# Loads of background builds issued two to three steps ahead, short-conv input tracked by sixths, closing norms moved into the next stage

**Profile.** How to read it: one execution, slowest core, us unless ns; L and a number is a source line. 1 busy time by engine, 2 the same in 40 slices (tenths; PEclk the granted TensorE clock), 3 DMA queues, 4 the chain that set the end, 5 groups by cost and what they waited for, 6 DMA issues and landing times.

```text
span 5628.8 us, 98387 instructions; the slowest of 8 cores (5590.5 to 5628.8 us)
## 1 busy us (share of the span) xinstructions
PE 5157.0 (92%) x35040; PEld 3437.8 (61%) x35040; DVE 2620.5 (47%) x3770; ACT 1675.4 (30%) x3146; POOL 1935.7 (34%) x1792
## 2 busy tenths in 40 slices
PE   5799999679999999999999995956999999999997
PEld 2466665446666666666676763733666666666665
DVE  3433323477777777200124232346777777721112
ACT  2111111135555555100022311303555555520000
POOL 0000002257777777211100101014777777731111
PEclk8899999889999999999999997977999999999998
DMA  6133316657665544746553534354875323275764
GB/s 157 31 60 57 61 51 215 202 104 115 124 110 106 110 99 98 257 172 223 194 174 129 194 126 140 113 175 101 119 120 96 68 61 67 59 251 179 265 222 160
DMA packets 201428, 754.91 MB, mean 134 GB/s; under 512 B 21872, under 2 KB 68464, under 8 KB 167664
## 3 DMA queue, kind: packets, MB, share of 16 engines
q0 software_dynamic: 31744, 197.15, 21.8%
q1 hardware_dynamic: 142416, 318.67, 17.1%
q10 hardware_dynamic: 26784, 232.80, 12.0%
HBM read 821.04 MB, written 204.32 MB: 182 GB/s over the span
## 4 chain that ended last, share of the span: by engine, by line
PE 59%; DVE 12%; DMA 10%; POOL 8%; issue 7%; ACT 2%; SPq 1%; DVEq 0%; POOLq 0%; ACTq 0%
PE ps L222 59%; DMA xl<-xs 7%; POOL X L242 4%; DVE Tg L245 4%; DVE wA L242 3%; POOL mo L242 3%; DMA wB<-f_up 1%; POOL s L242 1%; DMA xw<-xh 1%; DVE xb L242 1%; DVE h L242 1%; ACT Tg L239 1%; ACT s L239 1%; DVE ht L245 1%; DVE h L245 1%
## 5 line engine op out<-in xcount | busy, mean ns | idle before, releaser
L222 PE MATMUL ps<-h,wA 128*128 128x344 bf16 x14784 | 2210.7, 311 | 107.8 <-ACT s L239 70.5
L222 PEld LDWEIGHTS ps<-h,wA 128*128 128x128 bf16 x14784 | 1440.2, 98 | 879.5 <-issue 174.0
L222 PE MATMUL ps<-mB,wD 128*128 128x342 bf16 x8360 | 1214.9, 308 | 2.4 <-DMA wD<-wdn 2.4
L242 POOL TENSOR_TENSOR acc<-acc,sq 128x684 f32<-128x684 f32 (+5 forms) x180 | 293.3, 1629 | 2273.4 <-ACT sq L239 2273.4
L222 PEld LDWEIGHTS ps<-mB,wD 128*128 128x128 bf16 x8360 | 817.9, 98 | 399.6 <-issue 4.3
L222 PE MATMUL ps<-hA,wa 128*128 128x343 bf16 (+2 forms) x4560 | 693.5, 316 | 54.7 <-DVE hA L245 54.7
L222 PEld LDWEIGHTS ps<-hA,wa 128*128 128x128 bf16 x4560 | 451.9, 99 | 294.4 <-issue 60.3
L242 POOL TENSOR_TENSOR X<-X,c 128x344 f32<-128x344 f32 x528 | 540.8, 1024 | 116.1 <-POOL X L242 95.5
L239 ACT ACTIVATE sq<-xb 128x684 f32<-128x684 f32 (+5 forms) x165 | 127.6, 773 | 1459.1 <-DVE xb L242 1425.7
L242 DVE TENSOR_TENSOR xb<-xb,ps 128x684 f32<-128x684 f32 (+6 forms) x272 | 165.8, 614 | 752.9 <-PE ps L222 558.5
L245 DVE SCALAR_TENSOR_TENSOR Ta<-ps,cst,Ta 128x684 f32<-128x684 f32 x528 | 478.2, 926 | 48.5 <-ACT Ta L239 18.6
(11 more groups left out here) (74 smaller groups left out, 3606.3 us busy)
## 6 DMA issues: line engine op xcount, KB each, us to landing
wD<-wdn ACTq DMA_DIRECT2D x96, 1408.0 KB, 7.6
wb<-wb ACTq DMA_DIRECT2D x72, 1024.0 KB, 5.9
mq<-mo SPq DMA_DIRECT2D x264, 171.0 KB, 6.2
wA<-f_up POOLq DMA_DIRECT2D x88, 512.0 KB, 6.5
wB<-f_up POOLq DMA_DIRECT2D x88, 512.0 KB, 8.7
wdn<-f_dn POOLq DMA_DIRECT2D x32, 1408.0 KB, 21.2
mB<-mq SPq DMA_DIRECT2D x24, 1197.0 KB, 13.3
xl<-xs SPq DMA_DIRECT2D x80, 343.0 KB, 4.5
```

The costliest lines, as they stand in the source:

```text
L222: ins = e.matmul(bk(bank, col0, col0 + n), l, r, start=(start and i == 0), stop=(stop and i == m - 1), skip_group_check=not start)
L242: S.op(eng, lambda e: e.tensor_tensor(out=out, in0=a, in1=b, op=op), reads=reads, writes=writes)
```

**Old kernel.**

| | us |
|---|---|
| median of 3 runs | 5623.03 (5619.26 to 6380.89) |
| profiled execution, its own time | 5630.44 |
| span of the profiled core (slowest of 8) | 5628.8 |
| TensorE busy | 5157.0 |
| VectorE busy | 2620.5 |
| GpSimd busy | 1935.7 |
| ScalarE busy | 1675.4 |
| chain that ended last: TensorE / VectorE / DMA / GpSimd | 59% / 12% / 10% / 8% |

**Reference program.**

```python
def reference(x, ...):
    for i in range(DEPTH):                      # 2 layers
        h = rmsnorm(x, a_norm or b_norm)
        x = x + (short_conv_mixer(h) if i == 0 else spatial_gating_mixer(h))
        x = x + conv_ffn(rmsnorm(x, f_norm[i]), ...)
    return rmsnorm(x, final_norm)

def short_conv_mixer(h, w_in, w_conv, w_out):   # mixer A
    gb, gc, xs = jnp.split(h @ w_in, 3, axis=-1)
    return (gb * causal_dwconv3(gc * xs, w_conv)) @ w_out

def spatial_gating_mixer(h, w_in, v_norm, w_s, b_s, w_out):   # mixer B
    u, v = jnp.split(gelu(h @ w_in), 2, axis=-1)
    v = rmsnorm(v, v_norm)                      # then 128x128 causal mixing of positions, 8 groups
    return (u * (mixed(w_s, v) + b_s)) @ w_out

def conv_ffn(h, w_up, conv_w, conv_b, w_down):
    g, a = jnp.split(causal_dwconv3(h @ w_up, conv_w) + conv_b, 2, axis=-1)
    return (silu(g) * a) @ w_down
```

**Change tried.**

- `hAk` gives keys by the six windows AX in place of the 342-element keys.
- The first loads: the weights wa1 wait for the first sixth of x in place of wa0; wa2 waits for wa1 and now also for the second sixth of x. The product order of the first windows changes: unit (0, 0), then unit (1, 0) between the norm steps of the second sixth, then (0, 1), (1, 1), (2, 0), (2, 1), then windows 2 to 5.
- `ahead` splits a build into a load step and a work step: the first step of the queue issues `depth` loads, and each work step issues the load that lies `depth` further. Depth is 2 (3 for the third tile of an FFN input, which borrows Tg buffers) in `h_build`, and the number of buffers (2 or 3) in `b_h`; xl gets one buffer more in both, and two in place of one for the first hB. The buffers Tg and their keys are widened to 688 columns for it (cut from the diff, as is the argument `last` of `proj` at its calls).
- The norm of the last tile of a stage (`stat_fin`) is not issued at the stage's end: in the FFN it comes after the third product of the first set, in mixer B after its first product. The final stage keeps it where it was.

```diff
@@ -317,7 +317,7 @@
         wload[j] = s
 
     def hAk(c, t0, t1):
-        return hA.k(c * L + t0, c * L + t1)
+        return [(hA.id, c * 6 + w) for w, (a, b) in enumerate(AX) if a < t1 and t0 < b]
 
     def a_norm(w):
 
@@ -357,6 +357,18 @@
 
     bg = deque()
 
+    def ahead(loads, works, depth):
+
+        def first():
+            for f in loads[:depth]:
+                f()
+
+        def step(i):
+            works[i]()
+            if i + depth < len(loads):
+                loads[i + depth]()
+        return [first] + [lambda i=i: step(i) for i in range(len(works))]
+
     def pump(n):
         while n > 0 and bg:
             bg.popleft()()
@@ -369,7 +381,7 @@
         n2 = n + 2
         c0 = t0 - 2
         p, wi = w // 2, w % 2
-        if wi == 0:
+        if (p, j) not in ytile:
             ytile[p, j] = M.new("y", Y0 + p * YT + j * YS, 2 * n, BF16, n)
         bks = [nbank() for _ in range(3)]
         bgb, bgc, bxs = bks
@@ -381,7 +393,6 @@
                     S.op("pe", lambda e, part=part, b=b, kk=kk: e.matmul(
                         bk(b, 0, n2), s[:, (part * 16 + kk) * 128:(part * 16 + kk + 1) * 128], hA[:, kk * L + c0:kk * L + c0 + n2],
                         start=(kk == 0), stop=(kk == NCH - 1)), reads=s.k(0, 1) + hAk(kk, c0, c0 + n2), writes=[pk(b)])
-            each(0)
         else:
             for part in (2, 1, 0):
                 b = bks[part]
@@ -407,36 +418,35 @@
         n = AX[w][1] - AX[w][0]
         return [k for g in range(4) for k in xw[w, g].k(0, 4 * n)]
     a_xload(1, xk(0))
-    load_wa(1, wload[0].k(0, 1))
+    load_wa(1, xk(0))
     a_xload(2, xk(1))
-    load_wa(2, wload[1].k(0, 1))
+    load_wa(2, wload[1].k(0, 1) + xk(1))
     sqs, hs = a_norm(0)
     for f in sqs + hs:
         f()
+    a_unit(0, 0, fine=True)
     sqs, hs = a_norm(1)
-    a_unit(0, 0, (lambda n: [f() for f in sqs]), True)
-    for f in hs:
+    sqs[0]()
+    sqs[1]()
+    a_unit(1, 0)
+    for f in sqs[2:] + hs:
         f()
-    for w in range(6):
-        if w + 3 < 6:
-            a_xload(w + 3)
-        todo = deque()
-        if 2 <= w + 1 < 6:
+    todo = deque()
+
+    def each(k):
+        for _ in range(k):
+            if todo:
+                todo.popleft()()
+    for w in range(1, 6):
+        a_xload(w + 2) if w + 2 < 6 else None
+        if w + 1 < 6:
             sqs, hs = a_norm(w + 1)
             todo.extend(sqs + hs)
-        for j in range(3):
-            if w == 0 and j == 0:
-                continue
-
-            def each(k):
-                for _ in range(k):
-                    if todo:
-                        todo.popleft()()
-            a_unit(j, w, each)
+        for j, v in ([(0, 1), (1, 1), (2, 0), (2, 1)] if w == 1 else [(j, w) for j in range(3)]):
+            a_unit(j, v, each)
             if w == 5:
                 load_wa(j + 3)
-        while todo:
-            todo.popleft()()
+        each(99)
     for j in range(3, NCH):
         for w in range(6):
             a_unit(j, w)
@@ -458,15 +468,21 @@
         def bkey(b, kk):
             return hp.k((b * 8 + kk) * N, (b * 8 + kk + 1) * N)
 
+        got = {}
+
+        def fetch(kk):
+            for c in (kk, kk + 8):
+                b = got[c] = ring("xl", xlb)
+                z0 = 2 if zero else 0
+                load(b, z0, n, xs_d[si][:, c, t0 + z0:t1], reads=xkeys(si, c, t0 + z0, t1))
+
         def step(kk):
             def f():
                 ht = ring("ht", htb)
                 t21, t12 = ht[:, 0:N], ht[:, N:2 * N]
                 k21, k12 = ht.k(0, N), ht.k(N, 2 * N)
                 for c, outs in ((kk, ((blk(2, kk), bkey(2, kk)), (t21, k21))), (kk + 8, ((t12, k12), (blk(3, kk), bkey(3, kk))))):
-                    b = ring("xl", xlb)
-                    z0 = 2 if zero else 0
-                    load(b, z0, n, xs_d[si][:, c, t0 + z0:t1], reads=xkeys(si, c, t0 + z0, t1))
+                    b = got[c]
                     for w, (o, ok) in enumerate(outs):
                         z = 2 if (zero and w == 0) else 0
                         stt(o[:, z:N], b[:, w * NN + z:w * NN + N], cc(gcol + c), R[:, t0 + w * NN + z:t0 + w * NN + N], ALU.mult, ALU.mult,
@@ -480,12 +496,12 @@
                         (6, t12, k12, a22, k22, ALU.subtract), (5, t21, k21, a11, k11, ALU.subtract))):
                     tt({"d": "dve", "p": "pool"}[engs[i]], blk(b, kk), u, v, op, uk + vk, bkey(b, kk))
             return f
-        return [step(kk) for kk in range(8)]
+        return ahead([lambda kk=kk: fetch(kk) for kk in range(8)], [step(kk) for kk in range(8)], len(xlb) // 2)
 
 
     late = []
 
-    def proj(T, tiles, cps, get_w, si, xb, sq, acc, wins, after_c, last):
+    def proj(T, tiles, cps, get_w, si, xb, sq, acc, wins, after_c):
         a, b = tiles[T]
         n = b - a
         cs = [2 * cp + ci for cp in cps for ci in range(2)]
@@ -521,8 +537,6 @@
                 done()
             if i == NCH - 1:
                 late.append(lambda: (stat_fin(acc, n, a), after_c(T, -1)))
-                if last:
-                    late.pop(0)()
             after_c(T, i)
 
     def ring_plan(seq, nslots):
@@ -555,7 +569,7 @@
         return fup["h", p]
 
     def fup_x():
-        fup["xl"] = [M.new("xl", ZF + i * 2752, 688, F32, 688) for i in range(3)]
+        fup["xl"] = [M.new("xl", ZF + o, 688, F32, 688) for o in (0, 2752, 5504, 11008)]
         fup["ht"] = [M.new("ht", ZF + 8256 + i * 1376, 2 * N, BF16, N) for i in range(2)]
 
     def fup_w():
@@ -564,7 +578,7 @@
 
     def fup_t():
         fup["Ta"] = [M.new("Ta", ZF + 11008 + i * 2752, 684, F32, 684) for i in range(3)] + [M.new("Ta", ZT + 30272, 684, F32, 684)]
-        fup["Tg"] = [M.new("Tg", ZT + i * 2752, 684, F32, 684) for i in range(6)]
+        fup["Tg"] = [M.new("Tg", ZT + i * 2752, 688, F32, 688) for i in range(6)]
         o = ZT + 16512
         fup["S"] = {}
         for i, nm in enumerate(("s1", "s4", "s5", "c21", "c12", "X")):
...
@@ -692,6 +706,9 @@
             if prev2 and prev2.ty == 1:
                 up_mult(prev2)
             s.prod(s.bC, 1, 4, True)
+            while late:
+                rr["bank"] = 6
+                late.pop(0)()
             s.copy("s5", s.bC)
             s.comb("s4", "s4", "s5", ALU.subtract)
             s.comb("X", "s1", "s4", ALU.add)
@@ -785,7 +802,6 @@
         xbs = [M.new("xb", A0 + 154176 + i * 2752, 684, F32, 684) for i in range(3)]
         sq = M.new("sq", A0 + 162432, 684, F32, 684)
         accs = [M.new("acc", A0 + o, 684, F32, 684) for o in (165184, 171008)]
-        late = []
         NS = 48
         xbuf = {}
 
@@ -839,7 +855,7 @@
                 store(xs_d[si + 1][:, c, FST[p]:FS[p] + 684], X, 0, 684, [("x", si + 1, p, c)], view=X[:, o:684])
             if c == NCH - 1:
                 late.append(lambda acc=acc, p=p: (stat_fin(acc, 684, FS[p]), after(p, -1)))
-                if p == 2:
+                if p == 2 and last_x is not None:
                     rr["bank"] = 2 * ((n + 2) % 4)
                     late.pop(0)()
             if p < 2 and c == 3:
...
@@ -898,17 +914,20 @@
         hb = M.new("hB", place, NCH * 768, BF16, 768)
         bst["h", T] = hb
 
+        got = {}
+
+        def fetch(c):
+            b = got[c] = ring("bxl", xlb)
+            load(b, 0, n, xs_d[si][:, c, t0:t1], reads=xkeys(si, c, t0, t1))
+
         def f(c):
-            def g():
-                b = ring("bxl", xlb)
-                load(b, 0, n, xs_d[si][:, c, t0:t1], reads=xkeys(si, c, t0, t1))
-                for (u0, u1) in ((0, 384), (384, n)):
-                    stt(hb[:, c * 768 + u0:c * 768 + u1], b[:, u0:u1], cc(G_B + c), R[:, t0 + u0:t0 + u1], ALU.mult, ALU.mult,
-                        b.k(0, n) + R.k(t0 + u0, t0 + u1) + CK, hb.k(c * 768, c * 768 + 768))
-                if T == 2:
-                    S.op("dve", lambda e: e.memset(hb[:, c * 768 + n:c * 768 + 768], 0.0), writes=hb.k(c * 768, c * 768 + 768))
-            return g
-        return [f(c) for c in range(NCH)]
+            b = got[c]
+            for (u0, u1) in ((0, 384), (384, n)):
+                stt(hb[:, c * 768 + u0:c * 768 + u1], b[:, u0:u1], cc(G_B + c), R[:, t0 + u0:t0 + u1], ALU.mult, ALU.mult,
+                    b.k(0, n) + R.k(t0 + u0, t0 + u1) + CK, hb.k(c * 768, c * 768 + 768))
+            if T == 2:
+                S.op("dve", lambda e: e.memset(hb[:, c * 768 + n:c * 768 + 768], 0.0), writes=hb.k(c * 768, c * 768 + 768))
+        return ahead([lambda c=c: fetch(c) for c in range(NCH)], [lambda c=c: f(c) for c in range(NCH)], len(xlb))
 
     def b_first():
         wb = [M.new("wb", PZ + i * 8192, 4096, BF16, 4096) for i in range(3)]
@@ -951,7 +970,7 @@
 
         def b_after(T, i):
             pump(2 if T == 2 else 1)
-        xl2 = [M.new("xl", ZF + i * 3072, 768, F32, 768) for i in range(2)]
+        xl2 = [M.new("xl", ZF + i * 3072, 768, F32, 768) for i in range(3)]
         sq = M.new("sq", ZF + 13792, 768, F32, 768)
         vb = M.new("v", A0 + 49280, 6 * 2048, BF16, 256)
```

(22 more changed lines are left out.)

**Predicted.** TensorE's waits were taken to lie on the path that sets the end, as stages follow one another there. Gains 35 + 65 + 45 + 18 + 25 = 188 us, less 20, about 168 us, gave 5455 us, range 5410 to 5525.

**Effect.** Faster: a run takes 3.6% less time than it did.

The changed kernel takes 5428.04 us (median of 4 runs, 5425.09 and up), the kernel before beside it 5632.15 us (4 runs, 5619.26 and up). The ratio is 0.9643, 95% interval 0.961 to 0.9676. That is faster, by 3.6%, some 200 us.

What follows compares the result with a forecast made beforehand.

Steps and rivals of the forecast that it cites:

- the start: Mixer A's first products: tracking hA by sixths removes waits for the next sixth's norm; 35 of 54.7 us back.
- mixer A's projections: Mixer A's output projections: same pattern as mixer B's projections with fewer waits; 18 us back.
- the closing norms: Stage ends: closing sum moves behind three products of the next stage, evictions before it no longer wait; 25 of 58.5 us.
- the deduction for new waits: 20 us taken off the gain for new waits in the first up-projection sets and for shared transfers.
- Second projection of mixer B: Mixer B's second output projection: builds wait for their own loads with evictions queued behind on VectorE; 65 us back.
- The third: Mixer B's third output projection: neither TensorE nor VectorE is full, so the loads set the pace; 45 us back.
- The way to the other side: SyncE's queue: a load ahead waiting for its buffer delays xb, nothing gained; about 5735 us, slower by over 2% 0.02.

**Why the prediction was right.**

The forecast was 5455 us with 5410 to 5525; 5428 us was measured. The direction, the size and the main cause were right. Its sum came to 168 us of gain, and some 200 were found; two terms of it were sized well, two were too small and two too large. In part the sum came close because these errors cancel: the start and mixer A's projections brought 47 us more than forecast, the closing norms some 18 us less, and the deduction for new waits was some 12 us larger than needed where it was expected.

**The main cause: loads that are issued ahead of their build.** It was said that VectorE stands on the load of a build while the evictions of the projection wait behind it in its queue. This is the measured main cause. With each load put back directly before its build, and everything else as changed, the kernel took 5578.4 us in place of 5426.2: 152 of the roughly 200 us are the lead's. Taken away one at a time, the lead costs 152 us, the new keys 42 us and the late norms 7 us, together 201 us, against the 197 us between the medians of the two kernels. In mixer B's second projection VectorE waited 16 times for xl, 108.0 us in all, before the change, and 106.1 us with the lead taken away; in the changed kernel not at all. What was cut is a ring: the load of a build stood in SyncE's queue behind the store of the chunk, the store waited for the chunk's eviction, the eviction stood in VectorE's queue behind the build before, and that build waited for its load. SyncE's timeline before shows one turn of it (store xs, load xl, load xb). The eviction of the chunk ended at 3395.09 us, and the build that needs this xl began at 3403.14 us, after 8.05 us of waiting:

```profile
3395.17 0.32 SPq L233 DMA_DIRECT2D xs<-xb  x1
3395.59 0.38 SPq L229 DMA_DIRECT2D xl<-xs  x1
3396.12 0.35 SPq L229 DMA_DIRECT2D xb<-xs  x1
```

So each of 16 chunks cost 4.9 to 8.6 us of waiting for a load in series and took about 9.5 us, with 4.5 us of products in it. The Trainium skill says that VectorE's queue is strict first-in, first-out ("TensorE: Matmul & The Clock Gate", the table at its head), and this case's timelines agree: in the second projection before the change each eviction but the first directly follows the build before it, for instance 5.91 us of waiting, 1.21 us of build and then the eviction.

**Second projection of mixer B, 65 us forecast.** It went from 156.6 to 85.0 us on the slowest core of each kernel, 71.6 us, and from 143.3 to 85.3 us in the median of the eight cores, 58 us. The third, 45 us forecast, went from 160 to 119 us: VectorE waited 51.0 us for xl in it before and 4.9 us after. Both terms held. The third keeps a remainder because there a chunk can pay for two FFN builds and VectorE is busy for 82 of 119 us, and it stands 13.8 us in it, and 10.5 us more across its end, on transfers of the next stage's weights (wB); the first of these waits was there before, with 12.1 us.

**Mixer A's projections, 18 us forecast.** They gained 37.9 us, and 32.4 of these go when the lead goes. The mechanism was right and the term too small: it took 18 of the 23.3 us of xb waits there, and all 23.3 us went; and it left out the clock. The granted clock in this stretch was 0.92 before and is 0.96 now, and TensorE's busy time for the same products fell from 245.5 to 230.9 us, 14.6 us. The two add up to the 37.9 us. VectorE waited 95.1 us for xl there before, 99.6 us with the lead taken away, and not at all in the changed kernel.

**Start, 35 us forecast.** Mixer A's input part became 62 us shorter. The mechanism was right: the keys of the buffer hA, 342 elements each over rows of 2,056, made the products of one sixth wait for the norm of the next. With the keys alone put into the kernel before, the four cores whose clock stayed at 0.95 or more in the first 260 us reached the end of the part 53 to 61 us earlier than before. The 35 us were a good size for what they named: TensorE's waits for hA fell from 54.7 to 20.9 us in the changed kernel, 33.8 us. What came on top was not in the sum. TensorE's waits for the squares (sqr) fell from 37.3 to 23.4 us, less 4.3 us of a new wait for the weights wa, and the granted clock was left out: in the first 260 us (about the first two of the page's 40 slices) it was 0.86 of full speed before, and in the first 200 us 0.93 after, and TensorE's busy time for about 900 products fell from 163.8 to 147.0 us. The holes of 2 to 4 us between products had thus cost 17 us more than they measured. The Trainium skill describes a gate that lets through half of the pulses when the engine was little busy of late ("TensorE: Matmul & The Clock Gate", part 1, "What's actually happening"); the trace agrees in kind: in the kernel before, 16 products took 3.5 to 4.8 us directly behind seven of eight such holes and 2.50 us later on. The new order of loads and units adds little once the keys are right, 5 us in the median of those four cores, which is not clear of the scatter.

**Closing norms, 25 us forecast.** This term was too large. With the norms put back at the stage ends the kernel took 5431.6, 5433.1 and 5451.2 us, 7 us more between the medians, with intervals that overlap; 8.5 us are found at the entry to mixer B, and nothing behind mixer A. The step that failed is that 25 us of the wait for acc were taken as time that could be had, without asking which wait would end next. Behind mixer A the wait only changed its name: with the norm at the end TensorE waited 13.0 us for acc and 12.3 us for the weights wA, and with the late norm 28.8 us for wA, since VectorE cannot combine these weights before a 13.5 us transfer of f_up has landed. The acc row is a warning for readers of such rows: on the same core it is 31 to 38 us longer with the norms at the stage ends (40.5 us against 7.5 on core 6), and the kernel was slower by a fraction of that, since TensorE then waited for the next thing. And of the fall of this row from 58.5 to 12.5 us, 11.1 us are the same wait under the name h.

**Deduction for new waits, 20 us forecast.** The first up-projection became 8.3 us longer, and TensorE's waits for wA and s grew by 24.0 and 25.5 us over the span. The direction is what was expected, although it was not said which wait it would be, and the size was too large: at the entry to the first up-projection 13.8 us for acc and 5.6 us for wA before have become 28.8 us for wA, and the second up-projection became 4.7 us shorter. That the weight transfers now have less time before TensorE arrives fits these rows; no run tests it.

**The way to the other side.** It was said that a load ahead which waits for its buffer could hold back SyncE's queue and with it the next xb load, 5735 us. That wait exists and is small: SyncE waited for the buffer of a load ahead 8.4 us in 13 waits (longest 0.7) in the second projection of the changed kernel, and 32.1 us in 25 waits (longest 2.3) in the third. VectorE does wait 34.9 us in 12 waits for xb in the second, a row that was absent before, but this fits another reason: xb is still loaded one chunk ahead, a chunk now takes 5.2 us in place of 9.5, and the load takes 7.1 us from issue to landing (median; 6.5 before). No run with an earlier xb load was made. TensorE is busy for 71.4 of those 85 us all the same, and the one long wait left there is 13.6 us at the end for hB. With two ring buffers in place of three the projection took 86.7 us, practically the same.

**What to carry to other kernels.**

Where a background step shares an engine with the evictions of the running stage, and its own load ends that engine's idle time, split the step and issue the load two steps earlier. With a lead of two steps a projection took 87 us and with three 85; one step in place of two cost 14 us where a step has two loads; added buffers without the lead brought nothing there (155 us). Before moving work out of a wait, look for the wait that would end next: 25 us at the end of mixer A had two causes in a row of which only the last one counted, and taking the first away brought nothing. The keys by which a scheduler tracks a buffer should follow the windows in which it is written, since short waits that nothing requires cost clock as well.

**What was not expected.**

- Short holes cost more than their length. The changed kernel has 149.4 us less of waiting on TensorE, and its 35,040 products take 56.7 us less of busy time, more than a quarter of the whole gain. In mixer B's second projection the some 512 products took 81.4 us at a granted clock of 0.77 before, 82.5 us at 0.78 without the lead and 71.4 us at 0.93 with it.
- Two remedies for the same wait do not add up: the keys gave 53 to 61 us of mixer A's input part under the old order (cores 0 to 3), the order 19 us under the old keys, both together 62 us.
- With three loads in flight the transfers run at a mean of 262 GB/s in the second projection (159 before), and the wait moves to the load that was not issued earlier, 34.9 us for xb on VectorE, without reaching TensorE in full.
